# Work moved across stage boundaries in a hybrid decoder step: first differential products in retention's tail, u tiles loaded a stage earlier, x tiles ahead of constants

**Trace summary.** The page is one execution under the profiler, slowest core; times in us unless marked ns, Lnnn a source line. Parts: engine busy times, 40 slices in busy tenths (PEclk is TensorE's granted clock), DMA queues, the critical chain, the costliest instruction groups (busy, mean ns, idle before and its releaser), DMA issues. The chain is left out here.

```text
span 1755.1 us, 29261 instructions
## 1 busy us (share of the span) xinstructions
PE 1566.2 (89%) x8692; PEld 1194.9 (68%) x8692; DVE 999.0 (57%) x1829; ACT 651.8 (37%) x1818; POOL 978.7 (56%) x1924
## 2 busy tenths in 40 slices
PE   4899988898889869899999999999988975799999
PEld 3677766665657547777768787777876753566676
DVE  3476865765754436666456674456676563566123
ACT  5343322321323214465545655456544662000010
POOL 3477775775754268755387875646787453531000
PEclk8999999998999889999999999999999997899999
DMA  6474666686585567534476543754465153557541
GB/s 216 139 244 152 204 225 223 209 285 225 165 262 193 193 219 246 204 115 144 158 239 217 181 157 118 261 166 147 169 210 173 39 170 101 174 189 243 191 169 62
DMA packets 190622, 324.46 MB, mean 185 GB/s; under 512 B 19881, under 2 KB 86834, under 8 KB 182266
## 3 DMA queue, kind: packets, MB, share of 16 engines
q1 hardware_dynamic: 137122, 199.30, 35.1%
q10 hardware_dynamic: 50272, 114.87, 18.9%
q0 software_dynamic: 3072, 8.43, 1.3%
HBM read 277.99 MB, written 44.53 MB: 184 GB/s over the span
## 5 line engine op out<-in xcount | busy, mean ns | idle before, releaser
L316 POOL TENSOR_TENSOR s_ring<-s_ring,s_q_row 128x1024 f32<-128x1024 f32 x128 | 306.0, 2402 | 176.5 <-DMA s_ring<-in_cache_k 118.6
L1704 PE MATMUL s_z<-g_w_hi,g_h_tile 128*128 128x512 f32 x512 | 222.5, 435 | 21.8 <-DVE s_row L1663 11.0
L1121 PE MATMUL s_z<-g_w_hi,s_h_hi 128*128 128x512 f32 x512 | 223.6, 437 | 14.5 <-DVE g_w_lo L1004 14.5
L1444 ACT ACTIVATE s_p<-s_sc,s_neg_max 128x1024 f32<-128x1024 f32 (+4 forms) x192 | 167.7, 877 | 131.6 <-DVE s_neg_max L1628 102.9
L1122 PE MATMUL s_z<-g_w_lo,s_h_hi 128*128 128x512 f32 x512 | 205.1, 401 | 0.0
L1123 PE MATMUL s_z<-g_w_hi,s_h_lo 128*128 128x512 f32 x512 | 205.0, 400 | 0.0
L1706 PE MATMUL s_z<-g_w_hi,g_h_tile 128*128 128x512 f32 x512 | 202.8, 396 | 0.0
L1705 PE MATMUL s_z<-g_w_lo,g_h_tile 128*128 128x512 f32 x512 | 202.2, 395 | 0.0
L1753 PE MATMUL s_o<-s_v,s_aT 128*128 128x128 f32 x1088 | 154.3, 283 | 4.5 <-ACT s_aT L1425 4.5
L323 DVE TENSOR_REDUCE s_scores<-s_ring 128x16 f32<-128x1024 f32 x128 | 152.6, 1211 | 6.1 <-POOL s_ring L316 5.0
L780 ACT COPY s_v<-s_z 128x128 f32<-128x128 f32 x64 | 17.0, 265 | 350.6 <-PE s_z L1123 337.5
(11 more groups left out here) (262 smaller groups left out, 3340.3 us busy)
## 6 DMA issues: line engine op xcount, KB each, us to landing
s_ring<-in_cache_k SPq DMA_DIRECT2D x256, 256.0 KB, 3.4
s_ring<-in_cache_v SPq DMA_DIRECT2D x256, 256.0 KB, 3.2
g_h_tile<-h_split_scratch ACTq DMA_DIRECT2D x64, 1024.0 KB, 5.4
s_ring<-in_w_in SPq DMA_DIRECT2D x64, 256.0 KB, 3.6
s_w_raw<-in_w_in ACTq DMA_DIRECT2D x36, 256.0 KB, 4.8
s_table<-c_rope_ret ACTq DMA_DIRECT2D x64, 128.0 KB, 3.9
u_scratch<-s_gate POOLq DMA_DIRECT2D x32, 256.0 KB, 4.0
h_split_scratch<-s_h_hi ACTq DMA_DIRECT2D x32, 256.0 KB, 3.3
```

The costliest lines, as they stand in the source:

```text
L316: pool.tensor_tensor(slot[:], slot[:], bc(R.q_row[r % 2][:].unsqueeze(1), [P, 2, 512]), ALU.mult).then_inc(R.keys_times_q, 1)
L1121: pe.matmul(b[:], hi[:, c, :], g.w_hi[:, wc, :], start=(wc == 0), stop=False)
L1444: act.activation(dst, score_bank[e % 2][:, 0:w], ACT.Exp, bias=neg_max[a % 2][:, m:m + 1], scale=-1.0, accum_out=sums[a % 2][:, m, u:u + 1 ...
L1704: pe.matmul(z_bank[:], hi, g.w_hi[:, c, :], start=(c == 0), stop=False)
```

**Old kernel.**

| what | before |
|---|---|
| time, median of 3 runs | 1746.12 us (1745.63 to 1750.31) |
| the profiled execution: its own time, its span | 1756.91 us, 1755.1 us |
| TensorE busy, mean granted clock | 1566.2 us (89%), 0.955 |
| VectorE, ScalarE, GpSimd busy | 999.0, 651.8, 978.7 us |
| TensorE busy in 20-40, 600-640, 1480-1500, 1520-1540 us | 10.92 of 20, 23.74 of 40, 10.73 of 20, 9.38 of 20 us |
| granted clock there | 0.70, 0.74, 0.61, 0.58 |

**Computes.**

```python
def merge(x, o_ret, o_diff, rg, dg, g_ret_out, g_diff_out, lam_init, w_out):
    ...
    u = jnp.concatenate([o_ret * jax.nn.silu(rg), o_diff * jax.nn.silu(dg)], axis=-1)
    return x + jnp.einsum('bld,de->ble', u, w_out)

def reference(...):
    ...
        hp = rms_norm(yp, norm_g[l])
        rq, rk, rv, rg, dq, dk, dv, dg = project(hp, w_in[l], pos_p, q_norm_g[l], k_norm_g[l])
        o_ret, S_p = retention_prompt(rq, rk, rv)            # 4 heads, chunks of 128, running state
        o_diff = diff_prompt(dq, dk, dv, lam)                # 4 heads, softmax map 0 - lam * map 1
        yp = merge(yp, o_ret, o_diff, rg, dg, ret_out_g[l], diff_out_g[l], lam_init, w_out[l])
        ...
        past_k = cache_k[l][page_table].reshape(DEC_BATCH, past, H_DIFF, 2, DH_DIFF)   # 8 rows x 4096 keys
        past_v = cache_v[l][page_table].reshape(DEC_BATCH, past, H_DIFF, DV_DIFF)
        ...
        ys = merge(ys, o_ret, o_diff, rg, dg, ret_out_g[l], diff_out_g[l], lam_init, w_out[l])
```

**Patch.** Tile 0 of the differential stage is multiplied by its weights in retention's slot 65, into a bank that both stages now share (`g.z_bank`), so the h tiles are loaded from slot 63 on, and the differential stage's slot 0 holds no products. The first three u tiles are loaded at the end of the differential stage's SyncE queue, into a ring of three that lies where the head weights were; u has three buffers instead of two, y four instead of three. x tiles 3 and 4, the mask and the first three tables are sent before the first weights of the sample rows and before the constants, by SyncE (ScalarE sent the tables). Cache reads of the rows in retention move by a few slots, the last row ends a slot earlier, and the last row's statistics are read back from GpSimd's queue instead of SyncE's.

```diff
@@ -204,6 +204,7 @@
 
 
 HRING = 3
+U_RING = 3
 HALF_RING = 4
 
 
@@ -500,8 +501,10 @@
 
 
 RET_VALUES = [1, 1, 1, 1, 1, 1, 2]
-RET_PLAN = [(spread(4, [2, 1, 1, 1, 1, 1, 1, 1, 1, 1, 1, 1, 1, 2]), 17, spread(22, RET_VALUES))] + [
-    (spread(end - 11, [2, 1, 1, 2, 1, 1, 2, 1, 1, 2, 1, 1]), end, spread(end + 5, RET_VALUES)) for end in (29, 41, 53)]
+RET_PLAN = [(spread(6, [2, 1, 1, 2, 1, 1, 2, 1, 1, 2, 1, 1]), 17, spread(22, RET_VALUES))] + [
+    (spread(end - 11, [2, 1, 1, 2, 1, 1, 2, 1, 1, 2, 1, 1]), end, spread(end + 5, values))
+    for end, values in ((29, RET_VALUES), (41, [1, 1, 1, 1, 2, 2]))] + [
+    (spread(42, [2, 1, 2, 1, 2, 1, 2, 1, 2, 1, 1]), 52, spread(57, RET_VALUES))]
 RET_GROUPS = [(4, [0, 0, 1, 1]), (0, [3, 4, 5, 6]), (1, [8, 9, 10, 11]), (2, [13, 14, 15, 16])]
 DIFF_PLAN = [
     (spread(0, [2, 2, 1, 2, 1, 2, 1, 2, 1, 2]), 9, spread(14, [1, 0, 1, 1, 1, 1, 1, 1, 1])),
@@ -579,8 +582,8 @@
 
         R.tensors(sb, first_sem)
         bank = {n: ctx.enter_context(nc.psum_tensor(f"s2_{n}", [P, 512], F32))
-                for n in ("z0", "z1", "row", "turn", "inner", "o", "ds", "x")}
-        z_bank = [bank["z0"], bank["z1"]]
+                for n in ("z1", "row", "turn", "inner", "o", "ds", "x")}
+        z_bank = [g.z_bank, bank["z1"]]
         R.row_bank = bank["row"]
 
         x_junk = R.row_own[:].bitcast(BF16)
@@ -659,6 +662,10 @@
                 sp.dma_start(w_raw[c][:].rearrange("p (g x) -> p g x", g=4), w_src[c, :, 0:3 * NH + 1:NH, :]
                              ).then_inc(w_loaded[c], 16)
 
+            def load_table(n):
+                sp.dma_start(table[n][:].rearrange("p a c f -> p (a c f)"),
+                             io["c_rope_ret"][:, 4 * DH * n:4 * DH * (n + 1)]).then_inc(table_loaded[n], 16)
+
             load_x(0)
             sp.dma_start(g.ident[:], io["c_ident"]).then_inc(ident_loaded, 16)
             first_weights(0)
@@ -668,13 +675,19 @@
             for c in range(1, DC // 2):
                 first_weights(c)
             load_x(2)
+            load_x(3)
+            load_table(0)
+            load_x(4)
+            sp.dma_start(mask[:].rearrange("p h x -> p (h x)"), io["c_ret_mask"]).then_inc(mask_loaded, 16)
+            load_table(1)
+            load_table(2)
             sent = 0
             while sent < DC // 2:
                 row_load(sp, io, g, R, sent)
                 sent += 1
-            load_x(3)
+            for n in range(XRING + 1, X_EARLY):
+                load_x(n)
             sp.dma_start(g.pages[:], io["page_table"].rearrange("(o b) n -> o (b n)", o=1)).then_inc(pages_loaded, 16)
-            sp.dma_start(mask[:].rearrange("p h x -> p (h x)"), io["c_ret_mask"]).then_inc(mask_loaded, 16)
             const(causal_f, io["c_causal"])
             for i, v_ in enumerate((io["lambda_q1"], io["lambda_k1"], io["lambda_q2"], io["lambda_k2"])):
                 const(lam_in[:, i, :], v_.to_broadcast([P, DH]))
@@ -687,8 +700,6 @@
             const(g.rope_diff[:], io["c_rope_diff"])
             const(g.own_head[:], io["c_own_head"])
             const(g.pick_map[:], io["c_pick_map"])
-            for n in range(XRING, X_EARLY):
-                load_x(n)
             sp.wait_ge(zq_ready, 1)
             store_group(sp, io, zq, R, 0)
             sp.wait_ge(pages_loaded, 16)
@@ -809,8 +820,6 @@
             for c in range(2, DC):
                 split_w(0, c)
             square_x(2)
-            for s in range(TABLES - 1):
-                load_table(s)
             square_x(3)
             scale_x(2)
             for s in range(RET_SLOTS):
@@ -820,8 +829,8 @@
                     for x in range(DC // 2, DC):
                         split_w(k, x)
                 if s == 0:
+                    scale_x(3)
                     square_x(4)
-                    scale_x(3)
                 if s % 2 == 1 and s + 5 < X_TILES:
                     square_x(s + 5)
                 if s % 2 == 0 and s + 4 < X_TILES and s:
@@ -858,7 +867,7 @@
                     act.wait_ge(lam_sum, 1)
                     act.activation(lam_s[:], lam_s[:], ACT.Exp).then_inc(lam_exp, 1)
                 row_exp_act(act, R, s)
-                if s == TILES + 1:
+                if s == TILES - 1:
                     act.wait_ge(half_low, 2 * TILES)
                     for i in range(HALF_RING):
                         act.wait_ge(h_parked[i], 32 * parks_before(2 * TILES + i))
@@ -1124,6 +1133,17 @@
                 if chunks[-1] % 4 == 3:
                     last.then_inc(half_used, 1)
 
+            def products_after(chunks):
+                if chunks[0] == 0:
+                    pe.wait_ge(z_gated, TILES - 1)
+                    pe.wait_ge(g.h_loaded[0], 16)
+                h = g.h_tile[0][:].bitcast(F32R)
+                for c in chunks:
+                    pe.wait_ge(w_split, DC * NH + c + 1)
+                    pe.matmul(g.z_bank[:], h[:, 0, c, :], g.w_hi[:, c, :], start=(c == 0), stop=False)
+                    pe.matmul(g.z_bank[:], h[:, 0, c, :], g.w_lo[:, c, :], start=False, stop=False)
+                    pe.matmul(g.z_bank[:], h[:, 1, c, :], g.w_hi[:, c, :], start=False, stop=(c == DC - 1))
+
             def turn_x(n, half):
                 i = X_TURN[n, half]
                 pe.wait_ge(x_scaled, n + 1)
@@ -1197,8 +1217,12 @@
                 row_weights_pe(pe, g, R, s - 1)
                 row_values_pe(pe, R, s - 1)
                 row_steps_pe(pe, g, R, s - 1)
+                if s == TILES + 1:
+                    products_after(range(0, 4))
                 if is_block(c):
                     outputs(c)
+                if s == TILES + 1:
+                    products_after(range(4, DC))
                 if s < TILES:
                     products(s, range(6, 8))
                 if s == 0:
@@ -1249,7 +1273,7 @@
         R.tensors(sb, sem)
 
         psum = lambda n, w: ctx.enter_context(nc.psum_tensor(f"s3_{n}", [P, w], F32))
-        z_bank = psum("z", 512)
+        z_bank = g.z_bank
         turn_bank = psum("turn", 512)
         o_bank = psum("o", 512)
         k_bank = o_bank[:, P:3 * P]
@@ -1352,6 +1376,11 @@
                     if s == at + 2:
                         sp.wait_ge(R.z_taken, n + 1)
                         store_group(sp, io, zg, R, n)
+            sp.wait_ge(half_used, 2 * TILES)
+            first = (TILES - NT) // GROUP
+            sp.wait_ge(u_stored[first % len(u_stored)], 16 * (first // len(u_stored) + 1))
+            for n in range(U_RING):
+                sp.dma_start(g.u_in[n][:], io["u_all"][n * P:(n + 1) * P, :]).then_inc(g.u_loaded[n], 16)
             sp.wait_ge(R.z_stored, 16 * COLS * len(R.groups))
             for i in range(ZRING):
                 sp.wait_ge(kv_stored[i], 32 * len(range(i, TILES // 2, ZRING)))
@@ -1778,16 +1807,18 @@
                 a, c = s - SLAG, s - OLAG
                 groups = len(groups_of(c % NT)) if is_block(c) else 0
                 units = len(units_of(a % NT)) if is_block(a) else 0
-                if s < TILES:
+                if s == 0:
+                    pe.sem_inc(half_used, 2)
+                elif s < TILES:
                     products(s, range(0, 4))
                 for u in range(units):
                     score(a, 0, u)
-                if s < TILES:
+                if 1 <= s < TILES:
                     products(s, range(4, 6))
                 if groups >= 1:
                     turn_a(c, 0)
                 if groups <= 2:
-                    if s < TILES:
+                    if 1 <= s < TILES:
                         products(s, range(6, 8))
                     if groups >= 2:
                         turn_a(c, 1)
@@ -1830,7 +1861,7 @@
 PARTS = 4
 OUT_TILES = NT + 1
 OUT_SLOTS = PARTS * OUT_TILES
-Y_RING = 3
+Y_RING = 4
 AT_KEYS = 2
 AT_QUERY = 5
 AT_STATES = 8
@@ -1846,7 +1877,8 @@
         sb = lambda n, sh, d=F32: ctx.enter_context(nc.sbuf_tensor(f"s4_{n}", sh, d))
         sem = lambda n: ctx.enter_context(nc.semaphore(f"s4_{n}"))
         w_hi, w_lo = g.wo_hi, g.wo_lo
-        u_in = [sb(f"u_in{i}", [P, D]) for i in range(2)]
+        sb("u_place", [P, U_RING * D])
+        u_in = g.u_in
         y = [sb(f"y{i}", [P, D]) for i in range(Y_RING)]
         u_hi = [sb(f"u_hi{i}", [P, DC, P], F32R) for i in range(2)]
         u_lo = [sb(f"u_lo{i}", [P, DC, P], F32R) for i in range(2)]
@@ -1879,7 +1911,7 @@
         before = slice(0, R.first)
 
         kv_stored = sem("kv_stored")
-        u_loaded = [sem(f"u_loaded{i}") for i in range(2)]
+        u_loaded = g.u_loaded
         x_loaded = [sem(f"x_loaded{i}") for i in range(Y_RING)]
         stored = [sem(f"stored{i}") for i in range(Y_RING)]
         turned = sem("turned")
@@ -1928,9 +1960,8 @@
         @block.sync
         def _(sp):
             def load_u(n):
-                if n >= 2:
-                    sp.wait_ge(turned, 2 * n - 2)
-                sp.dma_start(u_in[n % 2][:], io["u_all"][n * P:(n + 1) * P, :]).then_inc(u_loaded[n % 2], 16)
```

(26 more changed lines are left out.)

**Estimate beforehand.** TensorE was busy for 89% of the span, so gains had to come from its idle stretches and low clock: 5 + 6 + 3.5 + 5.5 = 20, plus about 1; 1746.1 - 21 = 1725 us, between 1714 and 1736.

**Effect.** The edit hardly moved the run time (+0.36%).

The changed kernel took 1751.04 us, the median of 17 runs, against 1746.31 us before, also of 17: 1.0036 of the time before, with a 95% interval of 1.0018 to 1.0053. It is slower by about 6 us where a gain of 21 was forecast. The profiled execution of the changed kernel has a span of 1748.2 us, near its median; that of before, with 1755.1 us, lies some 9 us over its own.

The account below looks back on a forecast made before the run.

Parts of the forecast that it names:

- the term that the sum put at nothing: Retention's moved cache reads: given no term of their own in the sum, only allowed for in the range.
- the strongest way to a slower kernel: Retention: denser key and value schedule with earlier h tiles doubles TensorE's 25.3 us value-page waits, giving about 1751 us.
- The start: At the kernel's start, ScalarE's 4.79 us table-load block goes; GpSimd's rsqrt chain still serves x tiles singly: 5 us gained.
- The first boundary: Into the differential stage: 8.6 us of tile 0's products move to retention's tail, the boundary wait stays: 6 us gained.
- The second boundary: At the second stage boundary, the load is the last 3.53 us of an 11.8 us wait: 3.5 us gained.
- The second wait on u: The other 10.6 us wait on u shrinks, since TensorE then needs VectorE's own values: 5.5 us gained.
- The deeper y ring: More buffers for y: about 1 us gained, added to the other terms' 20.

**Why the prediction was wrong.**

It forecast 1725 us, 21 us faster; the kernel became 6 us slower. The main cause is the term that the sum put at nothing, leaving it to the range: the cache reads of retention, moved to free the tail. With these alone put back the kernel took 1741.7 us, 0.9967 of the time before where the changed kernel took 1.0036, 12 us of 1746; put alone into the kernel before they made it 1.0108 of its time. Two slots of retention, 51 and 52, show it: 17.4 and 18.5 us long where they took 8.7 and 9.5 before. TensorE takes four pairs of value pages in each, a doubled slot, and keys and values share a ring of six pairs. TensorE waits for pages, VectorE for TensorE, and SyncE for VectorE's key sums before it may send more (12.8 us in the two slots), while the DMA engines are busy for only 0.55 and 0.67 of the time. With the two doubled slots moved apart, the same pages in the same six slots, the time fell by 6.5 us, to 0.9999 of before; what makes the other half of the 12 us was not separated.

The prediction did name this as the strongest way to a slower kernel, "doubles the 25.3 us" of waits on value pages and "about 1751 us", and gave a slower kernel 5%. It had the right place, but that the time came out at 1751 us is luck: the whole wait grew from 25.3 only to 30.0 us, and the moved products, which it counted as a gain, cost too. The waits stood together, though: the two slots were 17.6 us longer than with the reads put back, 9.7 of it waiting and the rest mostly at the low clock. In return slot 53, doubled by the old reads, became 5.8 us shorter; over slots 48 to 53 the changed kernel is 13.7 us longer. That a doubled slot can be dear could be read from the kernel before: the row's only doubled slot there took 14.3 us, and the change makes two of them side by side.

Point by point:

- **The start, 5 us:** right. 5 us were forecast from the table load that blocked ScalarE. At the third slot the changed trace was 5.5 us ahead, at the fifth 6.3, and the wait behind the table load fell from 4.00 to 1.18 us. In the traces of five other kernels with the new start the lead at the fifth slot is 4.1 to 6.6 us, in the one with the old start 0.3.
- **The first boundary, 6 us from tile 0's products in retention's tail:** this step failed. "The boundary itself should stay" was wrong, since the products stand before and behind retention's last output: against the same kernel without them, VectorE opened the next stage 2.8 us later, with both level at retention's last slot. And the products had hidden something: the 8.6 us in which TensorE multiplied tile 0 were the time in which the first key pages were loaded and multiplied on GpSimd. Without it the gate for the second tile waited behind VectorE's key sums, and TensorE waited 5.4 us: the first pages came 9.5 us into the stage instead of 4.8, with the next 1 MB h tile now sent ahead of them (6.4 us from issue to landing against 2.6). Tile 1 started 4.5 us earlier, tile 2 1.9 us later, and since tile 2 then ran at a clock of 0.69 instead of 1.00, its gate came 4.5 us later. By the timed runs the moved products and h loads cost 0.33%, 5.8 us, in two comparisons (with the new reads 1.0036 against 1.0003, with the old ones 0.9967 against 0.9934); the intervals overlap in each, so the cost is likely, and a gain of 6 us is not what either pair shows.
- **The second boundary, 3.5 us:** right. With the u tiles loaded a stage earlier the wait went from 11.8 to 8.2 us.
- **The second wait on u, 5.5 us:** right. 10.6 us of waiting for the load became 5.8 us of waiting for VectorE's own values, as foreseen: 4.8 us less.
- **The deeper y ring, 1 us:** not separated by any run. From the last differential tanh to the end, both last terms and this one together, the traces give 350.2 us against 359.8: 9.6 us, where the prediction had 10. The traces of the other kernels with the new last stage give 349.2 to 350.4 us.

With reads and products both put back, what stays of the change took 0.9934 of the time before, 11.5 us less, against the 15 that those terms add up to; the interval (7.0 to 16.1 us) holds both. The traces bear out the mechanism of the start, the second boundary and the second wait on u; the loss came from the reads and from the one term that did not hold.

**What to carry to other kernels.**

A plan that moves reads closer is costed by its fullest slots, not by its mean: compare what one slot takes, and the one behind it, with what the ring holds, ask which engine frees a place, and look up how long the fullest slot of the kernel before already takes. Before work is moved off a stage's head, look which loads and which other engines' first steps run behind it; they become the wait. When a change moves several things, time it with each put back: here three parts of it gained 11.5 us and two lost 18.

**What the runs showed of the hardware.**

VectorE's operation that takes two 128x128 inputs from SBUF and splits the keys took 0.285 us on the median of its 64 times, and 2.42 us where it fell among GpSimd's key products. In the kernel with the keys one slot later:

```profile
645.22 2.42 DVE L1645 TENSOR_TENSOR s_k_parts<-s_zqk,s_k_parts 128x128 fp32r<-128x128 f32 x1
642.64 4.86 POOL L317 TENSOR_TENSOR s_ring<-s_ring,s_q_row 128x1024 f32<-128x1024 f32 x2 [0.18 <-POOL s_zqk L188]
```

and with reads and products put back, where it fell on a shorter product of GpSimd:

```profile
645.69 0.82 DVE L1641 TENSOR_TENSOR s_k_parts<-s_zqk,s_k_parts 128x128 fp32r<-128x128 f32 x1
645.45 0.92 POOL L1576 TENSOR_TENSOR s_gate<-s_gate,g_gout_diff 128x256 f32<-128x256 f32 x1
```

Each ended 0.14 us after the operation of GpSimd that it fell on: at 647.64 against 647.50, the end of the two key products, and at 646.51 against 646.37. The Trainium skill, "SBUF — State Buffer", section "SBUF: two separate sides", says that VectorE operations with two inputs in SBUF and GpSimd operations that read SBUF hold a shared pair of ports one at a time, for the whole instruction; these rows agree. Moving keys to other slots therefore also moves VectorE's time, which the prediction did not price; no run here separates what that cost.
